# The gated unit's projection is moved into the stick-breaking attention's stage (ring of four weight slots, fp32, one core)

## The chip, the cores and the metric

One core of one Trainium2 chip runs the whole program. The metric is the device time of that core in microseconds (us). Five engines appear: PE is TensorE (matmuls; PEld its weight loads), DVE VectorE, ACT ScalarE, POOL GpSimd, and SP SyncE, which only issues DMAs here.

## The reference, cut to what matters

A transformer block over 256 tokens of width 1024 (then a second block, which the change does not touch). Its mixing part computes, all in fp32:

```
q, k, v, u, gate_logits = split(h @ w_in)
gate_attn, gate_ssm = split(sigmoid(gate_logits + b_gate))
o_attn = stick_breaking_attention(q, k, v)              # 8 heads of 64
y      = gelu(ssm(u))                                   # s5_branch, (256, 512)
o_ssm  = y * sigmoid(y @ w_glu + b_glu)                 # the gated unit
merged = gate_attn * (o_attn @ w_branch_attn) + gate_ssm * (o_ssm @ w_branch_ssm)
...                                                     # @ w_out, norm, cross attention, FFN
```

The second block needs twelve tiles' worth of `silu(cond) @ ada_w + ada_b` (its modulation rows), which the first block computes beside its own work.

## The kernel before, in words

The program is a sequence of stages. Each opens its tiles (`K.stage()`), gives every engine a program (`nc.Block()`), and ends in a barrier of all five engines. Activations lie feature-major: 128 partitions of features by 256 tokens (`T`).

**Weights and the ring.** Every weight tile, 2 MB or 1 MB, goes through `K.ring`: four slots (`RING = 4`) of 128 x 4096 fp32. `queue_first_block` (L1729) lists the tiles in the order of their use; `Kit.issue` (L171) issues their DMAs from SP in that order. Before the DMA of tile g, SP waits on the counter `products` until the last matmul that reads the tile four places earlier in the list has run:

```
            if before >= 0:
                ...
                    sp.wait_ge(self.products.sem, self.done_at[before])
```

`done_at[g]` is set where the matmuls of tile g are written down. SP is in order, so one tile whose predecessor is used late holds back every tile behind it. Around the change the list reads: ada tiles 0 to 5 (for the scan stage), the gated unit's `ssm_w_glu` (called G here, 1 MB), six ada tiles (A0 to A5 here; A2 and A5 are two DMAs of 1 MB, the others one of 2 MB), `w_branch_attn` (BA), `w_branch_ssm` (BS), two tiles of `w_out`, then those of the cross attention. So the slot of G goes to A3, that of A0 to A4, A1's to A5, A2's to BA, A3's to BS, A4's and A5's to `w_out`.

**The stages around the change**, in this order:

- `stage_ssm_scan` (L1230) leaves `ssm_y`. It also multiplies the first six ada tiles.
- `stage_glu` (L1350) calls `linear_stage` (L766): four chunks of four matmuls (128 x 256 each, L801) into `linear_ps`, for each a sigmoid on ACT (L1357) and a product on DVE (L1364) into `o_ssm`.
- `stage_stick_breaking` (L828). Four pairs of heads go through a chain over all engines: `make_scores` (PE, L862, L863), four ACT operations of 128 x 768 (L911 to L917), two DVE operations (L960, L964), masks on POOL (L936), `sum_later` (PE, L871, L872), the subtraction on DVE (L971), the last exponential on ACT (L927), its mask on POOL (L944), `mix` (PE, L882, L883) and `store` (DVE, L975). Between these steps PE multiplies A0 to A5 (`ada_multiply`, L1848, eight matmuls a tile, in the order: A0 and A1 ahead of the loop over pairs, then A2 to A5, one in each iteration ahead of `mix`). At the end DVE copies the sums out of PSUM (`ada_move`, L1863), and PE turns the rows into columns by four small matmuls (`ada_turn`, L1858).
- `stage_merge` (L1369). PE waits for BA and BS together, then runs 64 matmuls (L1388, eight for each of eight output chunks); DVE first finishes the modulation rows (L1890, L1896), then gates and adds. ACT's only work is to issue the load of `mem` (1 MB, L387) on its own DMA queue.

Of the kernel before, what the change touches and what calls it, by code (L numbers as in the profile page):

```python
# [18 lines left out]
ACT = mybir.ActivationFunctionType  # L19
AX = mybir.AxisListType  # L20

P = 128
T = 256
# [13 lines left out]
SB_HEADS, SB_DIM = 8, 64  # L37
# [13 lines left out]
ADA = 12  # L51
ADA_SCAN = 6
# [772 lines left out]

def stage_stick_breaking(K, qT, kT, v, oT):  # L828

# [3 lines left out]
    pairs = SB_HEADS // 2  # L835
    names = ("xa_scores", "sb_scaled", "sb_size", "sb_soft", "sb_masked", "sb_sums", "sb_arg", "sb_weights", "sb_causal", "xa_mixed", "xa_stored")
    scores, scaled, size, soft, masked, sums, arg, weights, causal, mixed, stored = (K.counter(x) for x in names)
    with K.stage() as st:
        zs = K.sb("sb_zs", [P, 2, 2, W], ctx=st)
        ab = K.sb("sb_ab", [P, 2, 2, W], ctx=st)  # L840
# [2 lines left out]
        w = K.sb("sb_w", [P, 2, 2, W], ctx=st)  # L843
        z_ps = K.ps("sb_z", [P, 2, 512], st)
        r_ps = K.ps("sb_r", [P, 2, 512], st)
        o_ps = K.ps("sb_o", [P, 2, 512], st)
        ada_tiles = ADA - ADA_SCAN
        ada_multiply, ada_turn, ada_move = ada_beside(K, ADA_SCAN, ada_tiles)
        block = st.enter_context(nc.Block())

        def causal_parts(t, b):
# [3 lines left out]
        @block.tensor  # L855
        def _(pe):
            def make_scores(i):
                if i >= 1:
                    pe.wait_ge(scaled.sem, scaled.at(i))
                for h in range(2):  # L860
                    r = slice(SB_DIM * h, SB_DIM * h + SB_DIM)
                    pe.matmul(z_ps[:, h, 0:T], kT[r, i, 0:P], qT[r, i, 0:T], start=True, stop=True)  # L862
                    mm = pe.matmul(z_ps[:, h, T:W], kT[r, i, P:T], qT[r, i, P:T], start=True, stop=True)  # L863
                mm.then_inc(scores.sem, scores.tick())

            def sum_later(i):
                pe.wait_ge(masked.sem, masked.at(2 * (i + 1)))
                if i >= 1:
                    pe.wait_ge(arg.sem, arg.at(i))
                for h in range(2):  # L870
                    pe.matmul(r_ps[:, h, 0:W], K.after[:, :], sp_[:, i % 2, h, 0:W], start=True, stop=False)  # L871
                    mm = pe.matmul(r_ps[:, h, P:T], K.ones[:, :], sp_[:, i % 2, h, T:W], start=False, stop=True)  # L872
                mm.then_inc(sums.sem, sums.tick())

            def mix(i):
                pe.wait_ge(causal.sem, causal.at(2 * (i + 1)))
                if i >= 2:
                    pe.wait_ge(stored.sem, stored.at(i - 1))
                for h in range(2):
                    cols = slice(i * P + SB_DIM * h, i * P + SB_DIM * (h + 1))  # L880
                    o = o_ps[SB_DIM * h:SB_DIM * (h + 1), i % 2, :]
                    pe.matmul(o[:, 0:T], v[:, 0, cols], w[:, i % 2, h, 0:T], start=True, stop=False)  # L882
                    mm = pe.matmul(o[:, P:T], v[:, 1, cols], w[:, i % 2, h, T:W], start=False, stop=True)  # L883
                mm.then_inc(mixed.sem, mixed.tick())

            make_scores(0)
            ada_multiply(pe, 0)
            make_scores(1)
            ada_multiply(pe, 1)
            for i in range(pairs):  # L890
                sum_later(i)
                if i + 2 < pairs:
                    make_scores(i + 2)
                if i + 2 < ada_tiles:
                    ada_multiply(pe, i + 2)
                mix(i)
            for n in range(pairs + 2, ada_tiles):
                ada_multiply(pe, n)
            ada_turn(pe)

        @block.scalar
        def _(act):
            own = K.own["act"]

            def softplus_part(i):

                b = i % 2
                act.wait_ge(scores.sem, scores.at(i + 1))
                if i >= 2:
                    act.wait_ge(arg.sem, arg.at(i - 1))  # L910
                act.activation(zs[:, b], z_ps[:, :, 0:W], ACT.Copy, scale=SB_DIM ** -0.5).then_inc(scaled.sem, scaled.tick())  # L911
                act.wait_ge(scaled.sem, scaled.at(i + 1))
                act.activation(ab[:, b], zs[:, b], ACT.Abs).then_inc(own.sem, own.tick())
                act.wait_ge(own.sem, own.count)
                act.activation(ab[:, b], ab[:, b], ACT.Exp, scale=-1.0).then_inc(own.sem, own.tick())
                act.wait_ge(own.sem, own.count)
                act.activation(ab[:, b], ab[:, b], ACT.Ln, bias=1.0).then_inc(size.sem, size.tick())  # L917

            act.preload_act_table_set("natural_log_exp_and_others")
            softplus_part(0)  # L920
            softplus_part(1)
            for i in range(pairs):
                b = i % 2
                act.wait_ge(arg.sem, arg.at(i + 1))
                if i >= 2:
                    act.wait_ge(mixed.sem, mixed.at(i - 1))
                act.activation(w[:, b], t1[:, b], ACT.Exp).then_inc(weights.sem, weights.tick())  # L927
                if i + 2 < pairs:
                    softplus_part(i + 2)

        @block.gpsimd
        def _(pool):
# [17 lines left out]
        def _(dve):  # L950
# [21 lines left out]

            def store(i):
                dve.wait_ge(mixed.sem, mixed.at(i + 1))
                dve.tensor_copy(oT[:, i, :], o_ps[:, i % 2, 0:T]).then_inc(stored.sem, stored.tick())  # L975

            softplus(0)
            softplus(1)
            for i in range(pairs):
                finish_arg(i)  # L980
                if 1 <= i < pairs - 1:
                    softplus(i + 1)
                store(i)
            ada_move(dve)

        @block.sync
# [243 lines left out]
def stage_ssm_scan(K, S, uT, yT):  # L1230
# [4 lines left out]
    with K.stage() as st:  # L1235
# [5 lines left out]
        bu = K.ps("ssm_bu", [P, DRIVES, 512], st)  # L1241
        ps_ = K.ps("ssm_by_sine", [P, 2, 2, T], st)
        yp = K.ps("ssm_yp", [P, 2, 512], st)
        ada_multiply, _, _ = ada_beside(K, 0, ADA_SCAN)
        silued, cleared = K.counter("ada_silued"), K.counter("ada_cleared")
        block = st.enter_context(nc.Block())

# [99 lines left out]
            K.issue(sp, K.used)  # L1347

def stage_glu(K, yT, oT):  # L1350

    gated = K.counter("glu_gated")
    sig = K.sb("glu_sig", [P, 4, T], ctx=K.part)
    free = K.counter("linear_free")

    def evac(act, t, j, ps):
        return act.activation(sig[:, j, :], ps, ACT.Sigmoid, bias=K.col("ssm_b_glu", j))  # L1357

    def programs(block):
        @block.vector  # L1360
        def _(dve):
            for j in range(4):
                dve.wait_ge(free.sem, free.at(j + 1))
                dve.tensor_tensor(oT[:, j, :], yT[:, j, :], sig[:, j, :], ALU.mult).then_inc(gated.sem, gated.tick())  # L1364

    linear_stage(K, yT, 4, evac, kc=4, beside=lambda st: ({}, {}, programs))

def stage_merge(K, o_attn, o_ssm, gates, dst, mem):  # L1369

    nc = K.nc
# [2 lines left out]
    with K.stage() as st:  # L1374
        tmp = K.sb("merge_tmp", [P, 2, 2, T], ctx=st)
        ps = K.ps("merge_ps", [P, 4, 512], st)
        block = st.enter_context(nc.Block())

        @block.tensor
        def _(pe):  # L1380
            wa = K.tile(pe, g0, 4)
            ws = K.tile(pe, g0 + 1, 4)
            for c in range(KC):
                if c >= 4:
                    pe.wait_ge(took.sem, took.at(c - 3))
                for j, (w, o) in enumerate(((wa, o_attn), (ws, o_ssm))):
                    for k in range(4):
                        mm = pe.matmul(ps[:, c % 4, j * T:(j + 1) * T], w[:, k, c * P:(c + 1) * P], o[:, k, :],  # L1388
                                       start=k == 0, stop=k == 3)
# [4 lines left out]
        def _(dve):  # L1394
            own = K.own["dve"]
            added = K.counter("ada_added")
            ada_finish(K, 0, K.ada["t_ps"], added, added.at(0))(dve)
            for c in range(KC):
                dve.wait_ge(full.sem, full.at(c + 1))
# [352 lines left out]
def first_block(K):  # L1752
    gain = lambda name: (lambda c: K.col(name, c))
    with ExitStack() as K.part:
# [4 lines left out]
        with ExitStack() as banks:  # L1759
            with ExitStack() as ssm:  # L1760
# [13 lines left out]
                             loads=lambda sp: S["start_loads"](sp))  # L1774
                K.ada["ps"] = K.ps("ada_ps", [P, 512], banks)
                stage_ssm_scan(K, S, proj[:, 12:16, :], yT)
                K.ada["t_ps"] = K.ps("ada_t", [P, 512], banks)
            o_ssm = K.sb("o_ssm", [P, 4, T], ctx=K.part)
            o_attn = K.sb("o_attn", [P, 4, T], ctx=K.part)
            stage_glu(K, yT, o_ssm)  # L1780
            stage_stick_breaking(K, proj[:, 0:4, :], proj[:, 4:8, :], v, o_attn)
            memT, turned_mem, kT, qT = (K.sb(n, [P, KC, T], ctx=K.part) for n in ("memT", "mem_turned", "xa_kT", "xa_qT"))
            values = K.sb("xa_v", [P, TT, D], ctx=K.part)
            mem = Rows(K, values[:, :, :], turned_mem, memT, gain("norm_mem"))
# [48 lines left out]
def ada_beside(K, first, n):  # L1833
# [16 lines left out]
        mm.then_inc(full.sem, full.tick())  # L1850
        K.done_at[g] = full.count

    def turn(pe):

        tiles = K.ada["t_ps"][:, 0:4 * 2 * ADA].rearrange("p (i j r) -> p i j r", j=4, r=2)
        pe.wait_ge(free.sem, free.at(1))
        for j in range(4):
            pe.matmul(tiles[:, :, j, :], row[:, j * P:(j + 1) * P], parts[:, 0:2 * ADA], start=True, stop=True)  # L1858

    def move(dve):  # L1860

        dve.wait_ge(full.sem, K.done_at[g0 + n - 1])
        dve.tensor_copy(row[:, :], ps[:, :]).then_inc(free.sem, free.tick())  # L1863

    return multiply, turn, move

def ada_conditions(K, dve, act):
# [1775 lines left out]
```

## Time and profile before

| what | value |
|---|---|
| time, median of 3 runs | 2249.06 us (2248.74 to 2252.48) |
| the profiled execution's own time | 2250.82 us |
| its span | 2249.1 us |
| PE busy, share of the span | 2072.6 us, 92% |
| DVE, ACT, POOL busy | 30%, 21%, 11% |
| stick-breaking stage in the span | 209.6 to 245.4 us |
| merging stage | 245.5 to about 275 us |

### The profile page before, as it was taken

How to read it: one execution, taken by the hardware profiler on the slowest of the kernel's cores; microseconds unless marked ns; L12 is line 12 of the kernel's file. 1: busy time of each engine (PE TensorE's matmuls, PEld its weight loads, DVE VectorE, ACT ScalarE, POOL GpSimd, SP SyncE). 2: the span in 40 equal slices, each digit the busy share in tenths (PEclk: the TensorE clock that was granted, in tenths of full speed). 3: DMA queues.
4: the chain of work that ended last, by engine and by line, in shares of the span. 5: the costliest groups of instructions: out<-in, count | busy, mean ns of one | idle time of the engine just before them, and what ended most of it. 6: DMA issues, size and time to landing. Idle time of an engine off the chain costs nothing. (4 is left out here: it accounts for less than half of the span.)

```text
span 2249.1 us, 25627 instructions
## 1 busy us (share of the span) xinstructions
PE 2072.6 (92%) x10551; PEld 1339.1 (60%) x10551; DVE 667.3 (30%) x1475; ACT 477.2 (21%) x900; POOL 248.5 (11%) x373
## 2 busy tenths in 40 slices
PE   8997899999999998878889999889889899998888
PEld 6854687778887755567585443333478754443334
DVE  3565340257713235743322100000111311110002
ACT  2223131222213346444321000000021210000001
POOL 1034110111102133000100000000000000000000
PEclk9999999999999999979889999999989899999999
DMA  8462533359852221110368999999938499999995
GB/s 257 150 281 106 205 130 139 112 173 332 299 176 75 75 75 38 38 39 2 131 281 344 425 427 428 428 427 428 406 124 325 171 380 427 428 427 428 427 427 240
DMA packets 115250, 575.50 MB, mean 256 GB/s; under 512 B 16032, under 2 KB 39097, under 8 KB 85433
## 3 DMA queue, kind: packets, MB, share of 16 engines
q1 hardware_dynamic: 114159, 571.56, 63.5%
q10 hardware_dynamic: 970, 2.23, 0.3%
q8 instruction: 88, 1.44, 0.3%
q14 instruction: 33, 0.27, 0.0%
HBM read 572.72 MB, written 1.05 MB: 255 GB/s over the span
## 5 line engine op out<-in xcount | busy, mean ns | idle before, releaser
L3219 PE MATMUL ex_u<-ring,ex_xt 128*64 128x512 f32 x768 | 217.0, 609 | 16.4 <-DMA ring<-in_w 14.0
L801 PE MATMUL linear_ps<-hT,ring 128*128 128x256 f32 x960 | 211.6, 383 | 9.2 <-PEq L461 6.4
L3219 PE MATMUL ex_u<-ring_extra,ex_xt 128*64 128x512 f32 x896 | 201.7, 606 | 19.3 <-DMA ring_extra<-in_w 17.9
L801 PEld LDWEIGHTS linear_ps<-hT,ring 128*128 128x128 f32 x960 | 184.2, 192 | 36.1 <-issue 8.5
L2271 PE MATMUL dl_front<-dn_src,ring 128*128 128x256 f32 (+1 forms) x512 | 175.0, 497 | 2.0 <-DVE dp_cv L2440 2.0
L3335 DVE TENSOR_TENSOR ex_hid<-ex_hid,ex_u 128x512 f32<-128x512 f32 x32 | 22.0, 688 | 472.3 <-PE ex_u L3219 472.3
L3219 PEld LDWEIGHTS ex_u<-ring_extra,ex_xt 128*64 128x64 f32 x896 | 72.2, 139 | 145.8 <-issue 145.2
L1594 PE MATMUL ffn_ps<-hT,ring 128*128 128x256 f32 x704 | 153.9, 382 | 4.3 <-PEq L694 4.3
L1594 PEld LDWEIGHTS ffn_ps<-hT,ring 128*128 128x128 f32 x704 | 134.9, 192 | 23.4 <-issue 4.7
L3219 PEld LDWEIGHTS ex_u<-ring,ex_xt 128*64 128x64 f32 x768 | 70.8, 140 | 128.7 <-issue 128.7
L3219 PE MATMUL ex_u<-ring_late,ex_xt 128*64 128x512 f32 x384 | 129.8, 605 | 8.9 <-DMA ring<-in_w 5.0
L2271 PEld LDWEIGHTS dl_front<-dn_src,ring 128*128 128x128 f32 x512 | 98.1, 196 | 64.8 <-issue 58.2
L3186 PE MATMUL ex_yT<-ex_back,ex_ys 128*128 128x256 f32 x512 | 123.6, 385 | 0.0
L3186 PEld LDWEIGHTS ex_yT<-ex_back,ex_ys 128*128 128x128 f32 x512 | 92.3, 190 | 32.7 <-issue 22.7
L3152 POOL COPY ex_xt<-hT 128x256 f32 x60 | 24.1, 402 | 784.5 <-PE ex_u L3219 574.8
L3259 PE MATMUL ex_u<-ring,ex_hidT 128*64 128x512 f32 x400 | 109.9, 595 | 0.0
L3280 ACT ACTIVATE ex_hid<-ex_u 128x512 f32<-128x512 f32 x32 | 33.8, 1057 | 312.4 <-PE ex_u L3219 312.4
L3259 PE MATMUL ex_u<-ring_extra,ex_hidT 128*64 128x512 f32 x384 | 85.0, 595 | 0.0
L3219 PEld LDWEIGHTS ex_u<-ring_late,ex_xt 128*64 128x64 f32 x384 | 41.0, 140 | 65.5 <-issue 65.5
L3285 ACT ACTIVATE ex_hidT<-ex_hT_ps 128x512 f32<-128x512 f32 x32 | 19.1, 597 | 269.8 <-PE ex_hT_ps L3232 269.8
L3259 PE MATMUL ex_u<-ring_late,ex_hidT 128*64 128x512 f32 x240 | 74.5, 595 | 1.0 <-ACT ex_hidT L3285 1.0
L3259 PEld LDWEIGHTS ex_u<-ring,ex_hidT 128*64 128x64 f32 x400 | 33.7, 137 | 54.2 <-issue 54.2
(624 smaller groups left out, 2798.7 us busy)
## 6 DMA issues: line engine op xcount, KB each, us to landing
ring<-in_w SPq DMA_DIRECT2D x72, 2048.0 KB, 31.4
ring_extra<-in_w SPq DMA_DIRECT2D x68, 2048.0 KB, 30.6
ring_late<-in_w SPq DMA_DIRECT2D x36, 2048.0 KB, 30.9
ring<-in_ada_w SPq DMA_DIRECT2D x16, 2048.0 KB, 9.0
ring_extra<-in_w SPq DMA_DIRECT2D x24, 1024.0 KB, 21.4
ring<-in_ffn_w_up SPq DMA_DIRECT2D x22, 1024.0 KB, 7.7
ring<-in_w_in SPq DMA_DIRECT2D x8, 2048.0 KB, 9.3
ring<-in_ada_w SPq DMA_DIRECT2D x16, 1024.0 KB, 8.8
```

The costliest lines, as they stand in the source:

```text
L801: mm = pe.matmul(ps[:, q % banks, 0:n], w[:, k, j * P:(j + 1) * P], src[:, k, 0:n], start=k == 0, stop=k == kc - 1)
L1594: mm = pe.matmul(ps[:, c % 4, j * T:(j + 1) * T], w[:, j * KC + k, (c % per) * P:(c % per + 1) * P], src[:, k, :], start=k == 0, stop=k == ...
L2271: mm = pe.matmul(ps[:, h % 2, 0:segs * T], w[:, i, (h % 4) * P:(h % 4 + 1) * P], src[:, i, 0:segs * T], start=i == 0, stop=i == KC - 1)
L3152: ins = pool.tensor_copy(xt[:, 4 * i:4 * i + 4, H * a:H * a + H], part[:, :, bass.ds(start, H)])
L3186: mm = pe.matmul(yT[:, c // 2, c % 2, :], ys[:, c * P:(c + 1) * P], back[:, :], start=p == 0 and c % 2 == 0, stop=p == pairs - 1 and c % 2 ...
L3219: mm = pe.matmul(u[H * a:H * a + H, i, :], xt[:, k, H * a:H * a + H], cols, start=k == 0, stop=k == KC - 1, skip_group_check=True)
L3259: mm = pe.matmul(u[H * a:H * a + H, n, :], hidT[:, k, H * a:H * a + H], cols, start=k == 0, stop=k == fc - 1, skip_group_check=True)
L3280: act.activation(hid[:, :].rearrange("s (k q) -> s q k", k=fc), u[:, 0, :].rearrange("s (q k) -> s q k", k=fc), ACT.Silu).then_inc(silued. ...
L3285: act.activation(hidT[:, :, :], hT_ps[:, :, :], ACT.Copy).then_inc(turned_moved.sem, turned_moved.tick())
L3335: dve.tensor_tensor(hid[:, :].rearrange("s (k q) -> s k q", k=fc), hid[:, :].rearrange("s (k q) -> s k q", k=fc), u[:, 1, :].rearrange("s ...
```

## The change

- `stage_glu` is gone. `stage_stick_breaking` takes `yT` and `gated` (the former `o_ssm`). Its PE program has four calls `glu(j)`, each the four matmuls of one chunk: after `make_scores(0)`, after `make_scores(1)`, and in the first two iterations ahead of `ada_multiply`. The ada tiles move by one place: A0 after `glu(1)`, A1 to A4 in the four iterations, A5 after the loop.
- The four sigmoids stand on ACT behind the last exponential and wait for all sixteen matmuls; their products stand on DVE ahead of the last `store`.
- PSUM: `sb_o` falls from two banks to one, so that `mix(i)` waits for `store(i - 1)`; `glu_ps` takes two.
- `ada_turn` moves to the head of `stage_merge`, and DVE's finish of the modulation rows waits for it (`turned`).

```diff
 def stage_stick_breaking(K, qT, kT, v, oT, yT, gated):
...
+    glu_full, glu_open = K.products, K.counter("linear_free")
+    glu_tile = K.used
+    K.used += 1
...
-        o_ps = K.ps("sb_o", [P, 2, 512], st)
+        o_ps = K.ps("sb_o", [P, 512], st)
+        glu_ps = K.ps("glu_ps", [P, 2, 2, T], st)
+        sig = K.sb("glu_sig", [P, 4, T], ctx=st)
...
+            def glu(j):
+                w = K.tile(pe, glu_tile, 4)
+                for k in range(4):
+                    mm = pe.matmul(glu_ps[:, j // 2, j % 2, :], w[:, k, j * P:(j + 1) * P], yT[:, k, :], start=k == 0, stop=k == 3)
+                mm.then_inc(glu_full.sem, glu_full.tick())
+                glu_done.append(glu_full.count)
+                K.done_at[glu_tile] = glu_full.count
+
             make_scores(0)
+            glu(0)
+            make_scores(1)
+            glu(1)
             ada_multiply(pe, 0)
-            make_scores(1)
-            ada_multiply(pe, 1)
             for i in range(pairs):
                 sum_later(i)
                 if i + 2 < pairs:
                     make_scores(i + 2)
-                if i + 2 < ada_tiles:
-                    ada_multiply(pe, i + 2)
+                if i < 2:
+                    glu(i + 2)
+                ada_multiply(pe, i + 1)
                 mix(i)
-            for n in range(pairs + 2, ada_tiles):
+            for n in range(pairs + 1, ada_tiles):
                 ada_multiply(pe, n)
-            ada_turn(pe)
...
+            act.wait_ge(glu_full.sem, glu_done[-1])
+            for j in range(4):
+                act.activation(sig[:, j, :], glu_ps[:, j // 2, j % 2, :], ACT.Sigmoid,
+                               bias=K.col("ssm_b_glu", j)).then_inc(glu_open.sem, glu_open.tick())
...
-                store(i)
+                if i < pairs - 1:
+                    store(i)
+            for j in range(4):
+                dve.wait_ge(glu_open.sem, glu_open.at(j + 1))
+                dve.tensor_tensor(gated[:, j, :], yT[:, j, :], sig[:, j, :], ALU.mult)
+            store(pairs - 1)
             ada_move(dve)
...
 def stage_merge(K, o_attn, o_ssm, gates, dst, mem):
...
         @block.tensor
         def _(pe):
+            ada_turn(pe)
             wa = K.tile(pe, g0, 4)
             ws = K.tile(pe, g0 + 1, 4)
```

**SP, from A3's DMA to the two tiles of `w_out`.** The first row of each piece is A3's DMA and waits for G's last product. Before, it stands in the gated unit's stage, with a stage end (the two branch rows) behind it:

```order
L187 DMA ring<-in_ada_w 128x4096 [waits products]
L778 UNCONDITIONAL_BRANCH
L986 UNCONDITIONAL_BRANCH [waits barrier_Pool_Activation_PE_DVE_SP_release]
L187 DMA ring<-in_ada_w 128x4096 [waits products]
L187 DMA ring<-in_ada_w 128x2048 [waits products]
L187 DMA ring<-in_ada_w 128x2048
L187 DMA ring<-in_w_branch_attn 128x4x1024 [waits products]
L187 DMA ring<-in_w_branch_ssm 128x4x1024 [waits products]
L187 DMA ring<-in_w_out 128x8x512 [waits products] x2
```

And in the changed kernel:

```order
L187 DMA ring<-in_ada_w 128x4096 [waits products] x2
L187 DMA ring<-in_ada_w 128x2048 [waits products]
L187 DMA ring<-in_ada_w 128x2048
L187 DMA ring<-in_w_branch_attn 128x4x1024 [waits products]
L187 DMA ring<-in_w_branch_ssm 128x4x1024 [waits products]
L187 DMA ring<-in_w_out 128x8x512 [waits products] x2
```

The order of the DMAs is the same; all seven tiles now stand in one stage, and the first of them waits for a product that PE computes in that stage.

**PE, the second iteration of the loop over pairs, from its scores to its mix** (`sb_z` are the scores, `sb_o` the mixed values). Before, the ada tile is A3 in slot 2:

```order
L862 MATMUL sb_z<-proj 128x256 [waits sb_scaled]
L863 MATMUL sb_z<-proj 128x128
...
L1848 MATMUL ada_ps<-ring,ada_c 32x512 [waits slot2_landed]
L1848 MATMUL ada_ps<-ring,ada_c 32x512 x7
L882 MATMUL sb_o<-sb_w,proj 64x256 [waits sb_causal]
```

And now, where `glu_ps` is the last chunk of the gated unit and the ada tile is A2 in slot 1:

```order
L868 MATMUL sb_z<-proj 128x256 [waits sb_scaled]
L869 MATMUL sb_z<-proj 128x128
...
L895 MATMUL glu_ps<-ssm_y,ring 128x256 [waits slot2_landed]
L895 MATMUL glu_ps<-ssm_y,ring 128x256 x3
L1856 MATMUL ada_ps<-ring,ada_c 32x512 [waits slot1_landed]
L1856 MATMUL ada_ps<-ring,ada_c 32x512 x7
L888 MATMUL sb_o<-sb_w,proj 64x256 [waits xa_stored,sb_causal]
```

The last reader of G moved from a stage of its own to behind all four `make_scores`, two `sum_later`, one `mix` and two ada tiles; the product of A3 (slot 2) moved from this iteration to the next.

## Rows read from the trace of the kernel before

**Rows 1.** The page: busy time, share and instructions of each engine.
```profile
PE 2072.6 (92%) x10551; PEld 1339.1 (60%) x10551; DVE 667.3 (30%) x1475; ACT 477.2 (21%) x900; POOL 248.5 (11%) x373
```

**Rows 2.** Windows: stretch, length, busy PE, PEld, DVE, ACT, POOL, PEclk, DMA share, GB/s.
```profile
201.20:208.40 7.20, 7.14 (x32) 6.00 (x32) 1.27 (x3) 2.71 (x4) 0.00 (x0) 1.00 0.00 0
209.60:245.40 35.80, 27.01 (x200) 13.51 (x200) 13.30 (x18) 17.68 (x21) 8.67 (x16) 1.00 0.96 373
245.50:273.20 27.70, 27.70 (x121) 24.10 (x122) 8.36 (x20) 0.00 (x0) 0.00 (x0) 0.94 0.22 77
```

**Rows 3.** Timeline, the gated unit's stage.
```profile
201.24 7.14 PE L801 MATMUL linear_ps<-ssm_y,ring 128*128 128x256 f32 x32 [1.27 <-PEq L1235]
208.42 7.69 SPq L187 DMA_DIRECT2D ring<-in_ada_w  x4
```

**Rows 4.** Timeline, the stick-breaking stage up to its second sum.
```profile
209.64 1.28 ACT L919 ACT_TABLE_LOAD   x1 [0.74 <-PEq L778]
209.68 0.71 PE L862 MATMUL sb_z<-proj 64*128 64x256 f32 x4 [1.29 <-PEq L778]
...
216.91 0.91 PE L871 MATMUL sb_r<-sb_sp,after 128*128 128x384 f32 x2 [1.74 <-POOL sb_sp L936]
...
218.84 0.71 PE L862 MATMUL sb_z<-proj 64*128 64x256 f32 x4
...
219.70 1.92 PE L1848 MATMUL ada_ps<-ring,ada_c 128*32 128x512 f32 x16
...
222.30 0.66 PE L882 MATMUL sb_o<-sb_w,proj 128*64 128x256 f32 x4 [0.67 <-POOL sb_w L944]
...
223.11 0.91 PE L871 MATMUL sb_r<-sb_sp,after 128*128 128x384 f32 x2
```

**Rows 5.** Timeline of SP's queue, and landings of single DMAs (KB each, us to landing).
```profile
227.88 0.38 SPq L187 DMA_DIRECT2D ring<-in_w_branch_ssm  x1
...
ring<-in_ada_w SPq DMA_DIRECT2D x1, 2048.0 KB, 8.6
...
ring<-in_w_branch_ssm SPq DMA_DIRECT2D x1, 2048.0 KB, 10.0
...
ring<-in_xa_wk SPq DMA_DIRECT2D x1, 2048.0 KB, 7.8
```

**Rows 6.** Windows: SP's queue from A3's issue to BS's landing; an earlier stretch of ada tiles.
```profile
132.00:166.00 34.00, 32.41 (x193) 14.25 (x194) 32.17 (x56) 6.55 (x14) 18.68 (x15) 1.00 0.98 400
...
208.40:237.90 29.50, 21.98 (x163) 10.85 (x164) 11.69 (x15) 17.31 (x21) 7.91 (x14) 1.00 0.97 378
```

**Rows 7.** Timeline, the stage's end and the merging stage's start.
```profile
237.12 0.91 PE L871 MATMUL sb_r<-sb_sp,after 128*128 128x384 f32 x2
...
240.22 0.84 ACT L927 ACTIVATE sb_w<-sb_t 128x768 f32<-128x768 f32 x1 [6.16 <-DVE sb_t L971]
...
243.23 0.68 DVE L1863 COPY ada_row<-ada_ps 128x512 f32<-128x512 f32 x1
...
243.96 1.07 PE L1858 MATMUL ada_t<-ada_parts,ada_row 128*128 128x24 f32 x8 [1.13 <-DVE ada_row L1863]
245.30 0.40 ACTq L387 DMA_DIRECT2D xa_v<-in_mem  x1
...
245.48 3.15 PE L1388 MATMUL merge_ps<-o_attn,ring 128*128 128x256 f32 x8 [0.45 <-PEq L838]
```

**Rows 8.** Landings: w_out's second tile, its issue times, and L387's two loads.
```profile
L187 SPq DMA_DIRECT2D ring<-in_w_out x2: 368/368/368, 234.0 to 241.0; - x2
...
ring<-in_w_out SPq DMA_DIRECT2D x1, 2048.0 KB, 7.9
...
DMA to landing us min/median/max: 6.3/6.9/7.5
```

**Rows 9.** Windows: TensorE at the lower clock, here and behind a longer idle.
```profile
245.90:249.50 3.60, 3.60 (x11) 2.87 (x10) 0.18 (x3) 0.00 (x0) 0.00 (x0) 0.53 1.02 341
621.80:628.20 6.40, 5.72 (x14) 4.58 (x15) 0.48 (x3) 2.00 (x2) 0.82 (x10) 0.50 1.02 417
```

More of the change, by code:

```diff
@@ L824, in linear_stage, with stage_stick_breaking @@
     K.used = g0 + tiles
-def stage_stick_breaking(K, qT, kT, v, oT):
+def stage_stick_breaking(K, qT, kT, v, oT, yT, gated):
     nc = K.nc
@@ L845, in stage_stick_breaking @@
         r_ps = K.ps("sb_r", [P, 2, 512], st)
-        o_ps = K.ps("sb_o", [P, 2, 512], st)
+        o_ps = K.ps("sb_o", [P, 512], st)
+        glu_ps = K.ps("glu_ps", [P, 2, 2, T], st)
+        sig = K.sb("glu_sig", [P, 4, T], ctx=st)
         ada_tiles = ADA - ADA_SCAN
-        ada_multiply, ada_turn, ada_move = ada_beside(K, ADA_SCAN, ada_tiles)
+        ada_multiply, ada_move = ada_beside(K, ADA_SCAN, ada_tiles)
+        glu_done = []
         block = st.enter_context(nc.Block())
@@ L876, in mix @@
                 pe.wait_ge(causal.sem, causal.at(2 * (i + 1)))
-                if i >= 2:
-                    pe.wait_ge(stored.sem, stored.at(i - 1))
+                if i >= 1:
+                    pe.wait_ge(stored.sem, stored.at(i))
                 for h in range(2):
                     cols = slice(i * P + SB_DIM * h, i * P + SB_DIM * (h + 1))
-                    o = o_ps[SB_DIM * h:SB_DIM * (h + 1), i % 2, :]
+                    o = o_ps[SB_DIM * h:SB_DIM * (h + 1), :]
                     pe.matmul(o[:, 0:T], v[:, 0, cols], w[:, i % 2, h, 0:T], start=True, stop=False)
@@ L974, in store @@
                 dve.wait_ge(mixed.sem, mixed.at(i + 1))
-                dve.tensor_copy(oT[:, i, :], o_ps[:, i % 2, 0:T]).then_inc(stored.sem, stored.tick())
+                dve.tensor_copy(oT[:, i, :], o_ps[:, 0:T]).then_inc(stored.sem, stored.tick())
             softplus(0)
@@ L1243, in stage_ssm_scan @@
         yp = K.ps("ssm_yp", [P, 2, 512], st)
-        ada_multiply, _, _ = ada_beside(K, 0, ADA_SCAN)
+        ada_multiply, _ = ada_beside(K, 0, ADA_SCAN)
         silued, cleared = K.counter("ada_silued"), K.counter("ada_cleared")
@@ L1347, in _ @@
             K.issue(sp, K.used)
[L1350 to L1366, printed above, removed]
 def stage_merge(K, o_attn, o_ssm, gates, dst, mem):
@@ L1376, in stage_merge @@
         ps = K.ps("merge_ps", [P, 4, 512], st)
+        turned = K.counter("ada_turned")
+        ada_turn = ada_turning(K, turned)
         block = st.enter_context(nc.Block())
@@ L1396, in _ @@
             added = K.counter("ada_added")
+            dve.wait_ge(turned.sem, turned.at(1))
             ada_finish(K, 0, K.ada["t_ps"], added, added.at(0))(dve)
@@ L1776, in first_block @@
                 stage_ssm_scan(K, S, proj[:, 12:16, :], yT)
-                K.ada["t_ps"] = K.ps("ada_t", [P, 512], banks)
             o_ssm = K.sb("o_ssm", [P, 4, T], ctx=K.part)
             o_attn = K.sb("o_attn", [P, 4, T], ctx=K.part)
-            stage_glu(K, yT, o_ssm)
-            stage_stick_breaking(K, proj[:, 0:4, :], proj[:, 4:8, :], v, o_attn)
+            stage_stick_breaking(K, proj[:, 0:4, :], proj[:, 4:8, :], v, o_attn, yT, o_ssm)
+            K.ada["t_ps"] = K.ps("ada_t", [P, 512], banks)
             memT, turned_mem, kT, qT = (K.sb(n, [P, KC, T], ctx=K.part) for n in ("memT", "mem_turned", "xa_kT", "xa_qT"))
@@ L1851, in multiply @@
         K.done_at[g] = full.count
[L1853 to L1858, printed above, removed]
     def move(dve):
@@ L1863, in move, with ada_turning, turn @@
         dve.tensor_copy(row[:, :], ps[:, :]).then_inc(free.sem, free.tick())
-    return multiply, turn, move
+    return multiply, move
+def ada_turning(K, turned):
+    row, parts = K.ada["row"], K.ada["parts"]
+    tiles = K.ada["t_ps"][:, 0:4 * 2 * ADA].rearrange("p (i j r) -> p i j r", j=4, r=2)
+    def turn(pe):
+        for j in range(4):
+            mm = pe.matmul(tiles[:, :, j, :], row[:, j * P:(j + 1) * P], parts[:, 0:2 * ADA], start=True, stop=True)
+        mm.then_inc(turned.sem, turned.tick())
+    return turn
 def ada_conditions(K, dve, act):
```

## The prediction
> **What bounds the kernel now.** I read the page first: PE is busy 92% of the span [rows 1], so what delays PE's next matmul is what counts. Then the windows around the change [rows 2]: in the gated unit's stage PE works all the time and the DMAs do nothing (share 0.00); in the stick-breaking stage PE is busy 27.0 of 35.8 us, and the DMAs are at share 0.96; the merging stage is PE alone, 27.70 of 27.70 us. So the stage in the middle has room on PE, and its DMAs are nearly full. The third view is the timeline, for the time at which each piece starts [rows 3, 4, 7]. The reader should see in it that the first DMA of a long row, A3, is issued at 208.42, right behind the last matmul of the gated unit (201.24 + 7.14 = 208.38) [rows 3]: its slot was held by G. The fourth is SP's queue and the landings [rows 5], to see when PE can have the tiles it waits for.
>
> **What goes.** The gated unit's stage: stick-breaking starts at 201.24 and no longer at 209.68 [rows 3, 4], 8.44 us earlier. ACT's table load of 1.28 us at its head [rows 4] shifts with it. If nothing else stood in the way, this would be the gain.
>
> **What comes on PE.** Sixteen matmuls, 7.14 us in all [rows 3], so 1.78 us for each chunk; an ada tile takes 1.92 us, `sum_later` 218.84 - 216.91 = 1.93, `make_scores` 219.70 - 218.84 = 0.86, `mix` 223.11 - 222.30 = 0.81 [rows 4]. Ahead of the first `sum_later` two chunks stand where one ada tile stood: 201.24 + 2 x 0.86 + 2 x 1.78 + 1.92 = 208.4. `sum_later(0)` waits for POOL's mask, and that comes at 216.91 - 8.44 = 208.47 [rows 4]. These two chunks are just covered by that wait; without it they would cost 1.6 us. Then, without another wait: 208.47 + 1.93 + 0.86 + 1.78 + 1.92 = 214.96, at which `mix(0)` starts. Its own input is ready at 222.30 - 8.44 = 213.86, so the third chunk costs 1.1 us in the chain. `sum_later(1)` starts at 215.77, and the last chunk ends at 215.77 + 1.93 + 0.86 + 1.78 = 220.34.
>
> **What this does to the DMAs.** SP may issue A3 only then, at 220.4; before it was 208.42. Though the stage is 8.4 us earlier, its transfers start 12.0 us later. Everything on SP behind A3 is late with it: A4 and A5, which find their slots free and go at once, then BA, BS and both tiles of `w_out`. Merging waits for BS. Before, BS was issued at 227.88 and landed 10.0 us later, at 237.9 [rows 5], 7.6 us ahead of the merge's first matmul at 245.48 [rows 7]: that slack is smaller than the delay.
>
> From A3's issue to BS's landing five tiles took 29.5 us with the DMAs at share 0.97, 378 GB/s [rows 6]. The same five in the same order give 220.4 + 29.5 = 249.9. The lower bound is from the earlier stretch of ada tiles with 400 GB/s [rows 6]: 29.5 x 378/400 = 27.9 us, so 248.3. The branch tiles are the same as before and the share was 0.97, so I stay near the first and take 249.5.
>
> **ACT's load of mem.** It is issued at the head of the merging stage, which will now be before BS has landed. A bound from below is 0: `w_out`'s second tile, issued at 241.0, landed in 7.9 us though mem was issued at 245.30 [rows 7, 8], and a tile alone needs 7.8 [rows 5]; mem paid, 7.5 against 6.3 [rows 8]. From above it is all of its 1 MB at 400 GB/s, 2.6 us. The overlap will be longer here, so not quite nothing: I take 0.5. BS lands at 250.0.
>
> The Trainium skill speaks against the small figure ("DMA: Bandwidth & Descriptors", Queues, rings and completion order): each DMA engine takes turns between the queues that have work, a packet at a time. By that rule mem would take half of every engine until it is in, and the sum would be 2.1 us more than mine. The row of `w_out` shows no such loss, but mem came late in it, so the trace does not settle it.
>
> **PE in between.** A3 lands at 220.4 + 8.6 = 229.0 [rows 5]. Its product stands ahead of `mix(2)` on PE, so `mix(2)` starts at 229.0 + 1.92 = 230.9, and `sum_later(3)` at 231.7. The other tiles follow at (249.5 - 229.0) / 4 = 5.1 us each: A5 at 239.2. Its product ends at 241.1, DVE's copy takes 0.68 [rows 7], and merging opens at about 242.2. `ada_turn` (1.07 us [rows 7]) then runs while PE waits for BS anyway; it costs nothing, and would cost 1.1 us on PE without that cover. The same holds of the sigmoids: from `sum_later(3)` to the end of the last exponential it is 241.06 - 237.12 = 3.9 us [rows 7], so 235.6; a table load (1.28), four sigmoids (2.71 us of ACT's time before was four of them and part of a table load [rows 2], so about 0.5 each) and a product bring `store(3)` to about 239.7, ahead of A5's product. `sb_o` in one bank: `mix(i)` waits for a copy that DVE finished long before, nothing.
>
> **The clock.** In the merge's first microseconds TensorE is at 1.2 GHz: 3.6 us at 0.53 [rows 9], at half speed 1.8 us lost. Behind an idle of some 4.5 us it was low for 6.4 us at 0.50 [rows 9], 5.7 of them busy, 2.9 us lost. Now PE idles for almost 7 us ahead of the merge. The difference is between 0 and 1.1; I take 0.5.
>
> **The sum.** The merge's first matmul goes from 245.48 to 250.0, +4.5, and 0.5 for the clock: **+5.0 us**. Behind it PE works without a gap [rows 2], the two `w_out` tiles land by about 260 (5.1 us each), 20 us before the merge is through, and later DMAs are issued as PE frees their slots, so all that follows shifts alike. On the span that is 2254.1; the profiled execution itself took 2250.8, 1.7 more than its span, and the median of the runs is 2249.06. I add the difference to the median: 2254.1.
>
> **The rivals.**
> - *Faster: the stage's own chain decides, not the DMAs.* `sum_later(1)` is at 215.8; two periods of 7.0 us (237.12 - 223.11 = 14.0) bring `sum_later(3)` to 229.8 and the last exponential to 233.7. The tail is the 2.85 us of before (241.06 to 243.91) and about 2.1 more, as the table load, the sigmoids and the products stand in it: 238.6. With the barrier and `ada_turn` the merge begins at 240.0, 5.5 us earlier: **2243.6**. It decides if BS is there by 240.0, so if A3 is issued by 240.0 - 29.5 = 210.5. For it: PE has the room. Against it: SP's list has A3 behind G's last chunk, ten us later. 6%.
> - *mem takes turns with BS, and the clock costs in full.* BS at 249.9 + 2.6 = 252.5, merge +7.0, clock +1.1: **2257.1**. For it: the overlap covers all of BS's transfer. 13%.
> - *A tighter queue.* Tiles are queued back to back and land at the lower bound, 248.3, with nothing for mem and the clock: +2.8, **2251.9**. For it: before, the DMAs of A3 to A5 were issued over 7.69 us [rows 3], now at once. 24%.
> - *The change doesn't come through to the end:* some later stage has slack that takes the delay back, **2249.1**. Against it: no gap of PE's in the merge. 5%.
>
> **The numbers.** A measurement of this kernel can tell about 0.2%, 4.5 us, from no change, so the bounds are 2244.6 and 2253.6. The forecast has 52%, from 2252.9 to 2255.9; about 42 of these lie above 2253.6, 10 below. Slower is 0.42 + 0.13 = 0.55, same 0.10 + 0.24 + 0.05 = 0.39, faster 0.06. The range reaches from 2251.0 (below the tighter queue) to 2258.0 (above the case of mem), and leaves out the faster rival, the 5% and the tails.
>
> **What would show it.** Right: A3's DMA at about 220.4; in front of A3's product (third iteration) PE waits about 4 us for a landing; `ada_t` in the merging stage at 242 to 243 and then a wait of PE of about 7 us, ended by the DMA of `w_branch_ssm`; the merge's first matmul at 249 to 252. Wrong: a merge before 246, an issue of A3 before 218, or that first matmul right behind `ada_t` (then the chain decided). A merge at 252 with mem landing first is the second rival.

## The result, and the profile after

The changed kernel takes 2254.8 us (median of 17 runs, 2252.33 to 2259.52), the kernel before 2250.68 us in the runs taken beside it (17, 2248.74 to 2254.8). The ratio is 1.0021, 95% interval 1.0014 to 1.0028: 4.7 us slower, between 3.2 and 6.3. The prediction had 2254.1 us, +5.0, counted from the 2249.06 us of the first three runs. The kernel before is at 2250.68 over 17 runs, so +5.0 is to be set against +4.7; that the totals too lie within 0.7 us of each other is in part chance.

The page says little of it, since PE's busy time is the same as in [rows 1]:

```profile
span 2253.0 us, 25617 instructions
PE 2073.4 (92%) x10551; PEld 1339.9 (59%) x10551; DVE 667.8 (30%) x1475; ACT 477.0 (21%) x900; POOL 247.4 (11%) x373
```

The timeline of the stage shows it. These lines answer to [rows 3 to 5] and [rows 7]:

```profile
202.60 0.71 PE L868 MATMUL sb_z<-proj 64*128 64x256 f32 x4 [1.27 <-PEq L1259]
...
210.03 0.91 PE L877 MATMUL sb_r<-sb_sp,after 128*128 128x384 f32 x2
...
220.19 1.99 PE L895 MATMUL glu_ps<-ssm_y,ring 128*128 128x256 f32 x8
...
222.22 1.88 SPq L187 DMA_DIRECT2D ring<-in_ada_w  x4
...
224.15 0.52 SPq L187 DMA_DIRECT2D ring<-in_w_branch_attn  x1
...
230.66 3.30 PE L1856 MATMUL ada_ps<-ring,ada_c 128*32 128x512 f32 x16 [3.88 <-DMA ring<-in_ada_w]
...
234.03 0.38 SPq L187 DMA_DIRECT2D ring<-in_w_branch_ssm  x1
...
242.53 0.69 DVE L1864 COPY ada_row<-ada_ps 128x512 f32<-128x512 f32 x1 [0.22 <-PE ada_ps L1856]
247.05 0.40 ACTq L387 DMA_DIRECT2D xa_v<-in_mem  x1
247.09 1.83 PE L1878 MATMUL ada_t<-ada_parts,ada_row 128*128 128x24 f32 x8 [4.62 <-PEq L841]
...
250.88 3.49 PE L1396 MATMUL merge_ps<-o_attn,ring 128*128 128x256 f32 x8 [1.97 <-DMA ring<-in_w_branch_ssm]
```

The landing of `w_branch_ssm`, and the first matmul of the stage behind the merge:

```profile
ring<-in_w_branch_ssm SPq DMA_DIRECT2D x1, 2048.0 KB, 16.7
...
281.76 1.07 PE L405 MATMUL rows_ps<-ident,xa_v 128*128 128x128 f32 x8 [1.49 <-PEq L1379]
```

A3's DMA is issued at 222.22, when the last chunk is through (220.19 + 1.99). PE stands 3.88 us in front of A3's product, and in front of the merge until `w_branch_ssm` has landed at 234.03 + 16.7 = 250.7.

Each row of the table below is one profiled execution; the ratios are from all runs. The stage starts at another time in each profiled execution (201.24 before, 202.60 here; the code ahead of it is the same). So the executions are compared from PE's first matmul of the gated unit or the stick-breaking stage, whichever comes first (called the start). All columns behind the ratio are in us. The last column is the time from the start to PE's first matmul behind the merge (276.52 in the kernel before), and the column ahead of it the time from the merge's first matmul to that one.

| kernel | ratio to before (95%) | A3 issued | BS landed, behind A3's issue | merge begins | merge to next stage | start to next stage |
|---|---|---|---|---|---|---|
| before | 1 | 7.2 | 29.5 | 44.2 | 31.0 | 75.3 |
| the change | 1.0021 (1.0014 to 1.0028) | 19.6 | 28.5 | 48.3 | 30.9 | 79.2 |
| e1 chunks first | 0.9983 (0.9974 to 0.9992) | 9.1 | 28.3 | 41.7 | 29.4 | 71.0 |
| e2 queue swapped | 0.9982 (0.9973 to 0.9991) | 7.6 | 32.1 | 39.8 | 31.0 | 70.9 |
| e3 before, late load | 1.0024 (1.0013 to 1.0035) | 20.5 | 28.6 | 49.2 | 32.3 | 81.5 |
| e4 short queue | 1.0031 (1.0019 to 1.0044) | 19.6 | 30.5 | 50.2 | 31.3 | 81.5 |
| e5 middle sigmoids | 0.9988 (0.9978 to 0.9999) | 9.1 | 28.5 | 41.7 | 29.4 | 71.0 |
| e6 the change, middle sigmoids | 1.0024 (1.0015 to 1.0033) | 19.6 | 28.6 | 48.3 | 31.1 | 79.4 |
| e7 mem behind | 1.0020 (1.0011 to 1.0029) | 19.6 | 28.7 | 48.4 | 32.3 | 80.7 |
| e8 both ends | 0.9979 (0.9969 to 0.9990) | 9.1 | 28.5 | 39.3 | 31.7 | 71.0 |
| e9 A5 ahead | 0.9987 (0.9978 to 0.9995) | 9.1 | 28.5 | 40.8 | 31.6 | 72.4 |

Within the stages the change costs 79.2 - 75.3 = 3.9 us, inside the interval of the ratio. One of the eleven executions of e5 took 10590.35 us and is left out of its ratio as a slow one; why it was slow is not known.

### The profile page after: what moved, and what is told of

Read it like the earlier page. It is cut to its first block and busy times, and to the rows that moved or that the text cites. A ratio compares the mean times of both kernels' runs of the same rounds, so it can differ in the third digit from the quotient of the medians.

```text
span 2253.0 us, 25617 instructions
## 1 busy us (share of the span) xinstructions
PE 2073.4 (92%) x10551; PEld 1339.9 (59%) x10551; DVE 667.8 (30%) x1475; ACT 477.0 (21%) x900; POOL 247.4 (11%) x373
## 5 line engine op out<-in xcount | busy, mean ns | idle before, releaser
L3235 PEld LDWEIGHTS ex_u<-ring,ex_xt 128*64 128x64 f32 x768 | 70.9, 140 | 129.4 <-issue 129.4
L3235 PEld LDWEIGHTS ex_u<-ring_late,ex_xt 128*64 128x64 f32 x384 | 41.7, 140 | 65.5 <-issue 65.5
## 6 DMA issues: line engine op xcount, KB each, us to landing
ring_late<-in_w SPq DMA_DIRECT2D x36, 2048.0 KB, 30.9
```

The costliest lines, as they stand in the source:

```text
L3235: mm = pe.matmul(u[H * a:H * a + H, i, :], xt[:, k, H * a:H * a + H], cols, start=k == 0, stop=k == KC - 1, skip_group_check=True)
```

## The experiments

The theory at their start: G's slot comes free late, A3's DMA and all behind it on SP are late, and the merge waits for the last of five tiles. The rivals: the new tail (table load, sigmoids and products behind the last exponential, `ada_turn` in the merge), and SP's issue of the second `w_out` tile, which lasts 4 us and holds the barrier.

### e1: the chunks first

```diff
             make_scores(1)
             glu(1)
+            glu(2)
+            glu(3)
             ada_multiply(pe, 0)
...
-                if i < 2:
-                    glu(i + 2)
                 ada_multiply(pe, i + 1)
```

> All four chunks of the gated unit stand ahead of the first ada tile, so G's slot is free early; nothing else differs from the change (same tail, same sb_o bank, ada_turn in the merge). Late-queue theory: A3 is issued some 8.9 us behind the stage's start instead of 19.7, BS lands about 28.5 to 29.5 us later, so 38 us behind the start, and the merge's first matmul comes there or when the compute chain ends (about 39 to 41 us behind the start): 4 to 6 us faster than before, some 2244 to 2247. Rival, the tail (table load, sigmoids, products and the last store at the end, ada_turn in the merge): it stays, so the time stays at about 2254. Rival, SP's long issue of the second w_out tile holds the barrier: it goes only if the queue is less full then; the time would be between.

Measured: 2247.09 us, ratio 0.9983. A3 is issued 9.1 us behind the start, BS lands 28.3 later, and PE does not wait for it:

```profile
211.73 7.33 SPq L187 DMA_DIRECT2D ring<-in_ada_w  x4
...
243.40 1.04 PE L1878 MATMUL ada_t<-ada_parts,ada_row 128*128 128x24 f32 x8 [1.08 <-PEq L841]
244.29 1.97 PE L1396 MATMUL merge_ps<-o_attn,ring 128*128 128x256 f32 x8
```

The tail, `ada_turn` and the bank of `sb_o` are those of the change, and two chunks moved by some lines turn +4.7 into -3.8 us. The rival of the tail is out as the cause of the slowdown. The gain is 3.8 us, a little below the 4 to 6 expected; its interval of 1.8 to 5.8 doesn't exclude them.

### e2: the queue swapped, PE's order untouched

```diff
-    queue_columns(K, io["ssm_w_glu"][0], 512)
-    for g in range(ADA_SCAN, ADA):
+    for g in range(ADA_SCAN, ADA_SCAN + 3):
+        queue_ada(K, g)
+    queue_columns(K, io["ssm_w_glu"][0], 512)
+    for g in range(ADA_SCAN + 3, ADA):
         queue_ada(K, g)
...
-    glu_tile = K.used
-    K.used += 1
+    glu_tile = K.used + 3
```

(and `ada_beside` leaves out that place of the list.)

> G is listed behind A2 instead of ahead of A0; PE's program is that of the change, letter for letter. G's slot then goes to BA, and A3 takes A0's, free behind the first ada product. Late-queue theory: A3 issued about 7.5 us behind the stage's start, BS (which needs A3's product) lands about 39 us behind it, and PE no longer waits for A3 in the third iteration: 4 to 5.5 us faster than before, some 2245 to 2247. Rival, the tail or the new order on PE: no change against the changed kernel, about 2254.

Measured: 2246.36 us, ratio 0.9982. PE runs the same instructions in the same order as in the changed kernel, and only the slots differ. A3 is issued at 207.84, 7.6 us behind the start, and PE doesn't wait for its product; the merge begins at 39.8, behind a wait of 0.97 us for BS:

```profile
207.84 14.75 SPq L187 DMA_DIRECT2D ring<-in_ada_w  x4
...
240.12 2.85 PE L1395 MATMUL merge_ps<-o_attn,ring 128*128 128x256 f32 x8 [0.97 <-DMA ring<-in_w_branch_ssm]
```

With PE's order held, only the lateness of the transfers is left as the cause.

### e3: the kernel before, with A3 late and nothing else

```diff
+            if kc == KC:
                 K.issue(sp, g0 + tiles)
...
         def _(sp):
+            K.done_at[g_glu] = K.done_at[g_glu + 3]
             K.issue(sp, K.used)
```

(`g_glu` is G's place in the list; `kc == KC` leaves out the issue in the gated unit's stage.)

> The kernel before, with the stage of the gated unit in place, and only A3's DMA held back until A2's product (about 221.6 in the span before, 13.2 us later than it was). Late-queue theory: BS lands 28.5 to 29.5 us behind that, at 250 to 251, and the merge's first matmul moves from 245.5 to there: 4.7 to 6 us slower than before, about 2255 to 2257, with none of the change's other edits. Rival, the tail or the new order on PE: nothing of it is here, so the time is that of before within 0.1%.

Measured: 2257.2 us, ratio 1.0024, which is 5.4 us slower (2.9 to 7.9). The stage of the gated unit is still there, the tail is the old one, and the merge waits all the same:

```profile
221.83 1.84 SPq L187 DMA_DIRECT2D ring<-in_ada_w  x4
...
250.58 3.75 PE L1391 MATMUL merge_ps<-o_attn,ring 128*128 128x256 f32 x8 [2.08 <-DMA ring<-in_w_branch_ssm]
```

So the late issue suffices for a slowdown of that size, and e1 and e2 show that without it there is none.

### e4: the second w_out tile in the merging stage

```diff
         @block.sync
         def _(sp):
-            K.issue(sp, K.used)
+            K.issue(sp, K.used, until=K.used + 3)
```

> The changed kernel, but the second w_out tile is issued in the merging stage, so SP does not hang on its issue for 4 us at the end of the stick-breaking stage. The barrier then falls some 3.4 us earlier, ada_t runs there, and ACT's load of mem starts there, in the middle of BA's and BS's transfers. Late-queue theory: the merge still begins when BS lands, 0 to 2.6 us later than in the changed kernel (nothing if mem gives way, 2.6 if the engines take turns): 2254 to 2257. Rival, the barrier held by SP is the cause: the time falls by 2 to 3.4 us, to about 2251.

Measured: 2257.37 us, ratio 1.0031. The barrier falls 42.0 us behind the start and no longer at 44.4, which is 2.4 us earlier, and the merge begins 1.9 us later:

```profile
242.18 0.46 ACTq L387 DMA_DIRECT2D xa_v<-in_mem  x1
242.21 1.04 PE L1878 MATMUL ada_t<-ada_parts,ada_row 128*128 128x24 f32 x8 [1.08 <-PEq L841]
...
250.41 3.75 PE L1396 MATMUL merge_ps<-o_attn,ring 128*128 128x256 f32 x8 [7.16 <-DMA ring<-in_w_branch_ssm]
```

BS lands 30.5 us behind A3's issue and no longer 28.5. The ratio's interval overlaps the changed kernel's, so the timeline decides here: freeing the barrier gained nothing. The barrier held by SP is not the cause. In the changed kernel it even helped, since it kept mem's load out of BS's way (e7 tests this).

### e5: the sigmoids in the middle, on top of e1

```diff
                 if i + 2 < pairs:
                     softplus_part(i + 2)
+                if i == 2:
+                    act.wait_ge(glu_full.sem, glu_done[-1])
+                    for j in range(4):
+                        act.activation(sig[:, j, :], ...)
+                    act.preload_act_table_set("natural_log_exp_and_others")
...
-                if i < pairs - 1:
-                    store(i)
+                if i == 2:
+                    ...
+                store(i)
```

> The kernel with all four chunks ahead of the first ada tile, and the sigmoids moved from behind the last exponential to ACT's idle time between the third and the fourth; their products on DVE stand ahead of the third store. There BS lands some 4 us before the merge's first matmul, so the compute chain ends last and the tail (table load, four sigmoids, products) should be on the path: the merge begins about 2.1 us earlier behind the stage's start (39.6 instead of 41.7) and the time falls by 2 us, to 0.9974 of the kernel before. Rival: the table load back to the exponentials' set, or the products, come in the way of the last exponential: no gain, or 1 us slower.

Measured: 2247.16 us, ratio 0.9988, no gain over e1, and the merge begins at the same 41.7. The expectation missed. Its rival had the time right and the reason wrong: the last exponential starts 35.3 us behind the start, as in e1. DVE's copy now waits for PE, because A5's product stands behind the last mix:

```profile
238.14 1.92 PE L1857 MATMUL ada_ps<-ring,ada_c 128*32 128x512 f32 x16
...
240.13 0.69 DVE L1865 COPY ada_row<-ada_ps 128x512 f32<-128x512 f32 x1 [1.44 <-PE ada_ps L1857]
```

In e1 both pieces of work ended together: A5's product at 242.33 (240.40 + 1.93), the last store behind the sigmoid tail at 242.38 (241.96 + 0.42). The stage has two ends.

### e6: the same move in the changed kernel

The edit is e5's, made in the changed kernel.

> The same move of the sigmoids, made in the changed kernel itself, where BS lands last. Late-queue theory: no gain, the merge's first matmul still 48 us behind the stage's start, the time within 1 us of the changed kernel's (ratio 1.002 to the kernel before). Rival, the tail is what made the change slow: 2 us faster than the changed kernel.

Measured: 2254.31 us, ratio 1.0024, and the merge begins at 48.3, as the late-queue theory has it. Since e5 gained nothing either, this run alone would not have excluded the tail; e1 to e3 do.

### e7: mem behind the tiles, on top of e4

```diff
-        @block.scalar
-        def _(act):
-            mem.load(act, K.io["mem"][0])
-
         @block.sync
         def _(sp):
+            K.issue(sp, K.used, until=K.used + 4)
+            mem.load(sp, K.io["mem"][0])
             K.issue(sp, g0 + 2)
```

> The kernel with the second w_out tile issued in the merging stage, and the load of mem put on SP's queue behind that tile, so that it can't share the engines with BS. If the 2 us that the early load of mem cost (BS 30.5 us behind A3's issue instead of 28.5) come from the two queues taking turns, BS lands 28.5 us behind A3's issue again, and the time is the changed kernel's (ratio 1.002) though the barrier falls 4 us earlier. Rival, the 2 us come from something else in that kernel: BS stays at 30.5 us and the time at ratio 1.003.

Measured: 2254.3 us, ratio 1.0020. BS is back at 28.7 us behind A3's issue:

```profile
249.08 3.75 PE L1396 MATMUL merge_ps<-o_attn,ring 128*128 128x256 f32 x8 [5.22 <-DMA ring<-in_w_branch_ssm]
```

So mem's load on the other queue, ahead of BS's landing, is what made it 30.5 in e4: 1.8 to 2.0 us, of the 2.6 us that its 1 MB takes at 400 GB/s.

### e8 and e9: the two ends

e8 is e5 with this edit, e9 is e1 with it:

```diff
-                ada_multiply(pe, i + 1)
+                for n in ((1,), (2,), (3, 4), (5,))[i]:
+                    ada_multiply(pe, n)
                 mix(i)
-            for n in range(pairs + 1, ada_tiles):
-                ada_multiply(pe, n)
```

> All four chunks first, the sigmoids in the middle, and the product of A5 ahead of the last mix instead of behind it (A3 and A4 both in the third iteration, where PE had 2.3 us to spare). In the kernel with the middle sigmoids alone the merge began at the same 41.7 us behind the stage's start as without them, and DVE's last copy waited 1.4 us for A5's product. Theory of two ends: the stage ends with the later of two, the sigmoid tail on ACT and DVE, and A5's product on PE; with both gone the merge begins 1.5 us earlier, at 40.2, and the time is 1.5 us below that of the chunks-first kernel, ratio 0.9977. Rival: another wait sets the 41.7 us (BS, the barrier): no gain.

> All four chunks first, A5's product ahead of the last mix, but the sigmoids behind the last exponential as in the change. Theory of two ends: the sigmoid tail alone still ends the stage at the same time, 41.7 us behind its start, so no gain over the chunks-first kernel (ratio 0.9983). Rival, only A5's product was in the way: 1.5 us faster, as with both.

Measured: e8 2246.12 us, ratio 0.9979; e9 2247.27 us, 0.9987. With both ends gone (e8) the merge begins at 39.3, 2.4 us earlier than in e1 where 1.5 were expected; with A5's product alone moved (e9) at 40.8, 0.9 us earlier where none was expected. The 1.5 us between e9 and e8 are the price of the sigmoid tail. Both lose it again in the merge, whose first matmuls are slow: e8 loses 2.3 us there and has the same 71.0 us from the start to the next stage as e1, e9 loses 2.2 and ends at 72.4. The windows show where the low clock went (columns as in [rows 2], PE alone: stretch, length, PE busy, PEclk, DMA share, GB/s). In e1:

```profile
230.00:233.00 3.00, 0.68 (x8) 1.00 1.02 411
233.00:236.00 3.00, 3.00 (x10) 0.51 1.03 407
...
245.00:248.00 3.00, 3.00 (x15) 1.00 1.06 396
```

and in e8:

```profile
233.00:236.00 3.00, 2.23 (x19) 1.00 1.02 408
236.00:239.00 3.00, 1.39 (x11) 0.84 1.03 394
239.00:242.00 3.00, 3.00 (x11) 0.50 1.06 388
242.00:245.00 3.00, 3.00 (x9) 0.52 1.04 406
```

e1 is at 1.2 GHz within its chain, before the last exponential, and runs its merge at 2.4 GHz; e8 is the other way round. That also explains e9's earlier merge: PEclk is 1.00 in its chain from 224 to 236, and its last exponential starts 33.6 us behind the start and not 35.3. The four orders e1, e2, e5 and e8 all take 70.9 to 71.0 us, and the ratios of all five, e9 included, overlap. Each of the four is faster than both kernels; between them the runs don't decide.

## Why the prediction was right, point by point

- **The mechanism** was the predicted one: G's slot comes free late, the tiles behind it are late, and PE's wait for BS ends last ahead of the merge. e1 to e3 show it. Two smaller steps were wrong, and their errors cancelled; they are in the points on mem and on the stage's end.
- **A3's issue.** Predicted 220.4, which is 19.2 us behind the start; measured 19.6. Of the 0.4 us, 0.2 are there at the first `sum_later` already (7.4 us behind the start, 7.2 predicted).
- **From A3's issue to BS's landing.** Taken as 29.1 us between 27.9 and 29.5; measured 28.5, at 393 GB/s. e3 and e5 to e9 all give 28.5 to 28.7.
- **PE's wait for A3.** "about 4 us": 3.88. That the product then took 3.30 us and not 1.92 was not foreseen; PE had stood idle, and the clock was at 0.51 from 230 to 233. It cost nothing, because BS decides.

```profile
230.00:233.00 3.00, 2.34 (x12) 0.51 1.02 437
```

- **mem.** I took 0.5 of 0 to 2.6 us, for a load issued at the head of the merging stage, 41.0 us behind the start. In the changed kernel it cost nothing. It was issued only at 247.05, and by the DMA view its first packet moved at 250.7, just when BS had landed. In e4 the load went out at 242.18, 42.0 behind the start and so near where I had put it; its first packet moved at 245.85, nearly all of it moved ahead of BS's landing at 250.2, and it cost 1.8 to 2.0 us. So my term was 1.3 to 1.5 us too small for its own case. The rule that I set against my row (the Trainium skill, "DMA: Bandwidth & Descriptors", Queues, rings and completion order: the engines take turns between queues, a packet at a time) is borne out by e4: from 246 to 250 mem's queue moved 251 packets and SP's 257. The cost was most of the 2.6 us that I had worked out by that rule. The row of [rows 8] was no price for it, since mem came in at that tile's end.
- **The stage's end.** Predicted 242.2, 41.0 behind the start. DVE's copy did end at 40.6; the barrier fell at 44.4. This step failed: the working puts nothing for SP's issue of the second `w_out` tile, and it held the barrier until 246.64. The sum was spared, since `ada_t` still fitted ahead of BS, and PE waited 1.97 us for BS instead of seven. It was luck too: the late barrier also held mem's load back. With the barrier 42.0 us behind the start the kernel is e4, whose merge begins at +6.0 us and not at +4.5, with a ratio of 1.0031.
- **The merge's first matmul.** +4.5 predicted, 48.28 - 44.24 = +4.04 measured: 0.6 us from the queue and 0.5 from mem too much, 0.4 from A3's issue too little, and 0.15 between BS's landing (250.73) and PE's first matmul (250.88).
- **The clock.** The term of 0.5 us was wrong: from the merge's first matmul to the next stage it is 30.9 us, against 31.0. In e3 and e7 it is 32.3 us, so there more than the term was lost. The length of PE's idle time ahead of the merge, by which I had sized the term, does not order the runs: e4 waited 7.16 us in one piece and takes 31.3 us, e3 waited 2.08 us and takes 32.3. What differs is how long PEclk stays at 0.50 behind the merge's first matmul: about 3 us in the changed kernel, where it had fallen during `ada_t` already (0.57 from 247 to 248), 4 in e4, and 6 in e3 and e7. What sets that is open. The least is e1's 29.4 us, with the clock at 1.00 throughout.
- **The faster rival.** It was right in its condition and too hopeful in its price. With A3 issued at 9.1 us behind the start (the point was 210.5, 9.3), e1 is faster than before, by 3.8 us and not by 5.5. Its chain is not the one of the change, though: two more chunks ahead of the first sum, and the low clock inside it.
- **The sigmoid tail and ada_turn** were costed at nothing under the cover of BS, and e6 agrees: with the sigmoids moved out of the tail the merge begins at the same 48.3.

## What to carry to other kernels

Where weights go through a ring of slots in a fixed order, moving a product also moves the moment its slot comes free, and with it every load behind it; look at the queue's list before the engine's. A tile whose reader is spread over a stage should be listed so that its slot goes to a tile that is needed later (e2 did that without touching PE), or it should be multiplied in one piece (e1). And a transfer that is needed next can be delayed by a load on another queue (e4): start that one behind it (e7).

## What the runs showed of the hardware

**An issue can hold SP.** In the changed kernel SP's issue of a 2 MB tile lasted 4.11 us and not 0.37 as in [rows 8], with three 2 MB tiles still in flight (BA, BS and the first of `w_out`), and the stage's barrier waited for it; PE was idle 4.62 us:

```profile
242.53 4.11 SPq L187 DMA_DIRECT2D ring<-in_w_out  x1
```

It ended at 246.6, 1.0 us behind BA's landing (224.15 + 21.5). In e3 the same issue took 1.64 us and ended 0.8 us behind BA's landing, in e4 3.01 us and 2.0 behind it. In e1, where at most one other of these tiles was under way, it took 0.37. The count of tiles is not the rule, though: BA's issue in the changed kernel took 0.52 us with A3, A4 and A5 in flight, 6 MB as well, and in e2 it took 1.48 us with only A5's 2 MB. What makes an issue hold SP was not tested.

**A load's first packet comes late.** mem's first packet moved 3.7 us behind its issue in the changed kernel and in e4, and 2.7 us behind it in the kernel before (issued at 245.30, first packet at 248.0). So a load on a second queue starts to take its share of the DMA engines only then.

**The low clock moved; it did not go away.** In e1, e2, e5 and e8 some microseconds of work after PE's sparse stretch ran at 1.2 GHz, in the chain or in the merge, and the time from the start to the next stage was the same to 0.2 us. The earlier merge of e8 (2.4 us) was given back in the merge itself (31.7 us against 29.4). It is no law: e9 has its low stretch in the merge as well and takes 72.4. In the changed kernel the clock was low twice, in A3's product (0.51) and at the merge (0.50). Why it falls where it falls was not tested.
